# All pooling products run ahead of the eight turns, over two PSUM banks

## The chip, the cores and the metric

The kernel runs on one core of one Trainium2 chip. The metric is the device time of one execution in microseconds. The core's engines have one queue each: TensorE (PE; its weight loads are listed as PEld) multiplies from SBUF into PSUM, VectorE (DVE) and ScalarE (ACT) read PSUM and work on SBUF, GpSimd (POOL) and SyncE (SP) here mostly issue transfers. PSUM has 8 banks of 512 float32 columns.

## The reference

One decoder layer is computed for a prompt of 256 tokens and for 8 sequences with 4 new tokens each, all in float32. What matters for the change:

```python
z = _rms_norm(x, ln1_w) @ w_in          # q | k | v | u, 1024 columns each
# 16 heads of 64 from q, k, v: three dilated windows, merged by their softmax denominators
# pooling from u: four groups of 256 channels, trailing windows 2, 4, 8, 16
for gi, w in enumerate(POOL_WINDOWS):
    win_sum = cs[:, POOL_BUF + 1:POOL_BUF + 1 + L, sl] - cs[:, POOL_BUF + 1 - w:POOL_BUF + 1 - w + L, sl]
    cnt = jnp.minimum(pos + 1, w).astype(jnp.float32)[None, :, None]
    parts.append(win_sum / cnt - uf[..., sl])
d = jnp.stack(parts, axis=2)
y = jnp.einsum('nlgc,gce->nlge', d, w_pool.astype(jnp.float32)).reshape(n, L, C)
y = y * pool_scale.astype(jnp.float32)
x = x + concat(attn, y) @ w_o           # then the mixture of experts
```

## The kernel before

The program gives every engine a list of its own; the order within an engine is the order of the code, and engines wait for each other on counted semaphores. The stages are: norm and input projection (to 338 us of the profile), during which the scores of the 8 sequences against their cached keys are also made; the eight **turns**; the output projection, the router and the experts. All matrix products are issued by the helper `mm`, so they all stand under line 738 in the profile; transposes stand under lines of their own (884, 974).

A turn `i` handles one pair of prompt heads, the cached values of sequence `i`, and in between a part of the pooling. On TensorE (loop from L944) it goes: `head_scores(i)`, the scores of a head pair into banks 2 and 3; `windows(i)`, pooled differences of 128 channels into bank 7 by multiplying u with a constant matrix (four products); the first half of the value products of sequence i (`outputs`, bank 4); `turn_heads(i + 1)`, the next pair's queries and keys into bank 6; the second half of the value products; the **flips** (L964 to L967), which turn the normalised probabilities PP into banks 0 and 1; from turn 2 on `group_map(i - 2)`, two products of the pooling's linear map, into bank 7; two transposes of the value products into bank 5 (L974); and the **prompt output** (L978 to L981), into bank 4. Maps 6 and 7 stand behind the loop (L982), ahead of the output projection.

Beside it VectorE (L1306) adds the bias to the scores (L1309), takes maxima (L1313, L1315), waits for the exponentials, takes reciprocals (L1317) and scales the probabilities (L1320), which the flips wait for. ScalarE (L650) copies the windows out of bank 7 into `dT` (L654), computes four exponentials (L659), copies the next pair's heads (L641, L642), then the value products (L665), the flipped probabilities (L667, the prompt output waits for it), a map (`pool_out`, L647) and the prompt output (L671). Bank 7 is the only bank of the pooling: each of its 16 products waits for the eviction of the one ahead.

SyncE loads the values two sequences ahead in two buffers, each set when the value products of the turn two before it are done (`o_done`, L398). The output projection's first weights are issued at L404; the second half of them waits for all maps (`y_done`, L403), and so does the routing table (L413).

Of the kernel before, what the change touches and what calls it, by code (L numbers as in the profile page):

```python
# [20 lines left out]
ACT = mybir.ActivationFunctionType  # L21
AX = mybir.AxisListType

P = 128
# [4 lines left out]
TOK = SEQ + NS  # L29
# [136 lines left out]
def hybrid_layer(nc, a, o):  # L166
    ctx = ExitStack()
    with ctx:
        build(nc, a, o, ctx)


def build(nc, a, o, ctx):
# [3 lines left out]
    def sem(name):  # L176
        return ctx.enter_context(nc.semaphore(name))
# [15 lines left out]
    PS = ctx.enter_context(nc.psum_tensor("PS", [P, 8, TILE], F32))  # L193

    hT = HT[:, :].rearrange("p (c t) -> p c t", t=TOK)
# [6 lines left out]
    pscale = small[:, 160:168]  # L202
# [24 lines left out]
    dT = [zTs, ring[:, 3, 3 * AW:3 * AW + 2 * TOK].rearrange("p (c t) -> p c t", t=TOK)]  # L227
# [6 lines left out]
    wpool = ring[:, 5, 1792:3840].rearrange("p (g c e) -> p g c e", g=4, c=2)  # L234
# [40 lines left out]
    scored, sm_in, sm_exp, sm_norm, sm_turned, ptn_moved, ptm_moved = (  # L275
        sem(n) for n in ("scored", "sm_in", "sm_exp", "sm_norm", "sm_turned", "ptn_moved", "ptm_moved"))
# [3 lines left out]
    d_done, d_moved, y_done, y_moved = (sem(n) for n in ("d_done", "d_moved", "y_done", "y_moved"))  # L280
# [45 lines left out]
    def k_landed(n):  # L326

        return sum(64 if m % 2 else 16 for m in range(n % 3, n + 1, 3))

    TURN_BANKS = (6, 7, 0, 1)  # L330
    FIRST_BANKS = (7, 0, 1, 2)
    block = ctx.enter_context(nc.Block())
# [209 lines left out]
    def _(act):  # L542
# [51 lines left out]
        for g in range(32):  # L594
            i, q = g // 8, g % 8
# [42 lines left out]
        def heads_turned(i):  # L638

            act.wait_ge(pT, i + 1)  # L640
            act.activation(qT, PS[:, 6, 0:256], ACT.Copy, scale=SCALE).then_inc(qk_moved, 1)  # L641
            act.activation(kT, PS[:, 6, 256:512], ACT.Copy).then_inc(qk_moved, 1)  # L642

        def pool_out(k):

            act.wait_ge(y_done, k + 1)
            act.activation(hT[:, 8 + k, :], PS[:, 7, 0:TOK], ACT.Identity, scale=pscale[:, k:k + 1]).then_inc(y_moved, 1)  # L647

        heads_turned(0)
        for i in range(PAIRS):  # L650
            act.wait_ge(d_done, i + 1)
            if i >= 4:
                act.wait_ge(y_done, 2 * (i // 2) - 2)
            act.activation(dT[i // 2 % 2][:, i % 2, :], PS[:, 7, 0:TOK], ACT.Copy).then_inc(d_moved, 1)  # L654
            act.wait_ge(p_negmax, i + 1)
            for par in range(2):
                for q, (c0, c1) in enumerate(((0, 128), (128, 384))):
                    n = 2 * par + q
                    act.activation(PP[:, par, c0:c1], PP[:, par, c0:c1], ACT.Exp, bias=stat[:, 68 + n:69 + n],  # L659
                                   accum_out=stat[:, 76 + n:77 + n]).then_inc(p_exp, 1)  # L660
            if i + 1 < PAIRS:
                heads_turned(i + 1)
            act.wait_ge(o_done, i + 1)
            act.wait_ge(sOT, i)
            act.activation(OS, PS[:, 4, 0:256], ACT.Copy).then_inc(os_moved, 1)  # L665
            act.wait_ge(pPT, i + 1)
            act.activation(PPT, PS[:, 0:2, 0:384], ACT.Copy).then_inc(ppt_moved, 1)  # L667
            if i >= 2:
                pool_out(i - 2)
            act.wait_ge(pO, i + 1)  # L670
            act.activation(hT[:, i, 0:SEQ], PS[:, 4, 256:512], ACT.Copy).then_inc(po_moved, 1)  # L671
        for k in range(6, 8):
            pool_out(k)

        act.wait_ge(root_in, 7)
        for n in range(4 * 4 + 3):
# [59 lines left out]
    def _(pe):  # L736
        def mm(out, lhsT, rhs, start, stop):
            return pe.matmul(out, lhsT, rhs, start=start, stop=stop, skip_group_check=True)  # L738
# [7 lines left out]
        for n in range(12):  # L746
            k, g = n // 4, n % 4
# [5 lines left out]
            for q in range(4):  # L753
                c = 4 * g + q
                ins = pe.transpose(PS[:, TURN_BANKS[n % 4], q * m:(q + 1) * m], x_rows[0:m, k, c * P:(c + 1) * P],  # L755
                                   eye[0:m, 0:m])
# [130 lines left out]
        def head_scores(i):  # L887

            pe.wait_ge(qk_moved, 2 * i + 2)
            if i:  # L890
                pe.wait_ge(s_added, 2 * i)
            for c, (k0, k1) in enumerate(((0, 128), (128, 384))):
                for par in range(2):
                    r = slice(64 * par, 64 * par + 64)
                    ins = mm(PS[:, 2 + par, k0:k1], qT[r, c * P:(c + 1) * P], kT[r, 0:k1 - k0], True, True)
            ins.then_inc(pS, 1)

        def windows(i):

            g, ch = i // 2, i % 2  # L900
            if i:
                pe.wait_ge(d_moved, i)
            if i >= 3:
                pe.wait_ge(y_moved, i - 2)
            u0 = 3 * AW + g * GW + ch * P
            bank = PS[:, 7, :]
            mm(bank[:, 0:256], z[:, 0, u0:u0 + P], c_pool[:, g * 256:(g + 1) * 256], True, False)
            mm(bank[:, 128:256], z[:, 1, u0:u0 + P], c_pool[:, 1024 + g * 128:1152 + g * 128], False, True)
            mm(bank[:, 256:288], state[:, g * GW + ch * P:g * GW + (ch + 1) * P],
               c_pool[0:DEC_B * BUF, 1536 + g * 32:1568 + g * 32], False, False)  # L910
            mm(bank[:, 256:288], z[0:NS, 2, u0:u0 + P],
               c_pool[0:NS, 1664 + g * 32:1696 + g * 32], False, True).then_inc(d_done, 1)

        def group_map(k):

            g, eh = k // 2, k % 2
            pe.wait_ge(d_moved, min(k + 3, 8))
            if k >= 6:
                pe.wait_ge(y_moved, k)
            for ch in range(2):  # L920
                ins = mm(PS[:, 7, 0:TOK], wpool[:, g, ch, eh * P:(eh + 1) * P], dT[g % 2][:, ch, :], ch == 0, ch == 1)
            ins.then_inc(y_done, 1)

        def outputs(b, slots):
# [16 lines left out]
        turn_heads(0)  # L941
        pe.wait_ge(pool_in, 32)
        pe.wait_ge(state_in, 16)
        for i in range(PAIRS):  # L944
            head_scores(i)
            windows(i)
            if i == 0:
                pe.wait_ge(ptn_moved, 1)
                pe.wait_ge(o_zero, 1)
                pe.wait_ge(vn_in, 64)  # L950
            pe.wait_ge(v_in[i % 2], 96 * (i // 2 + 1))
            if i:
                pe.wait_ge(os_moved, i)
                pe.wait_ge(po_moved, i)
            outputs(i, (6, 0, 1, 2))
            if i + 1 < PAIRS:
                turn_heads(i + 1)
            outputs(i, (7, 3, 4, 5)).then_inc(o_done, 1)
            pe.wait_ge(p_norm, 2 * i + 2)
            if i:  # L960
                pe.wait_ge(ppt_moved, i)
            else:
                pe.wait_ge(zT_moved, 2 + 32)
            for par in range(2):  # L964
                for n in range(3):
                    ins = mm(PS[:, par, n * P:(n + 1) * P], PP[:, par, n * P:(n + 1) * P], flip, True, True)
            ins.then_inc(pPT, 1)  # L967
            if i >= 2:
                group_map(i - 2)
            pe.wait_ge(os_moved, i + 1)  # L970
            if i:
                pe.wait_ge(ot_moved, i)
            for half in range(2):
                ins = pe.transpose(PS[:, 5, half * P:(half + 1) * P], OS[:, half * P:(half + 1) * P], eye)  # L974
            ins.then_inc(sOT, 1)
            pe.wait_ge(ppt_moved, i + 1)
            for par in range(2):
                v0 = 2 * AW + i * P + 64 * par  # L978
                mm(PS[64 * par:64 * par + 64, 4, 256:512], z[:, 0, v0:v0 + 64], PPT[:, par, 0:256], True, False)
                ins = mm(PS[64 * par:64 * par + 64, 4, 384:512], z[:, 1, v0:v0 + 64], PPT[:, par, 256:384], False, True)  # L980
            ins.then_inc(pO, 1)  # L981
        for k in range(6, 8):  # L982
            group_map(k)

        pe.wait_ge(po_moved, PAIRS)
        pe.wait_ge(y_moved, 8)
        pe.wait_ge(ot_moved, DEC_B)
# [24 lines left out]
        for k, (t0, m) in enumerate(CHUNKS):  # L1012
            ins = pe.transpose(PS[0:m, 6, k * 20:(k + 1) * 20], LG[:, t0:t0 + m], eye[0:20, 0:20])
# [5 lines left out]
        for n, parts in enumerate((((tri, 0),), ((ones, 0), (tri, 1)), ((ones, 0), (ones, 1), (tri, 2)),  # L1019
                                   ((ones, 0), (ones, 1), (ones, 2)))):  # L1020
            for q, (m, k) in enumerate(parts):
                ins = mm(PS[:, 7, 4 * n:4 * n + 4], m, oh[k], q == 0, q == len(parts) - 1)
# [154 lines left out]
    def _(dve):  # L1177
# [16 lines left out]
        for n in range(12):  # L1194
# [3 lines left out]
            dve.tensor_tensor(hT[:, 4 * g:4 * g + 4, t0:t0 + m],  # L1198
                              PS[:, TURN_BANKS[n % 4], 0:4 * m].rearrange("p (c t) -> p c t", c=4),
                              ln1T[:, 4 * g:4 * g + 4].unsqueeze(2).to_broadcast([P, 4, m]),  # L1200
# [430 lines left out]
```

## Time and profile before

| | us |
|---|---|
| median of 3 runs | 1140.13 |
| lowest, highest run | 1136.99, 1141.19 |
| the profiled execution | 1137.56 |
| its span, first to last instruction | 1135.8 |
| TensorE busy in the span | 987.0 (87%) |
| VectorE, ScalarE busy | 271.2, 142.4 |

The page and the views below come from the one profiled execution; times in them count from the start of its span. A busy time of TensorE is modelled at its end, so the length of a step is best read from its start to the start of the next one. The granted clock (PEclk) is 1.00 at 2.4 GHz and 0.50 at 1.2 GHz; a mean in between is a stretch in which it changed.

### The profile page before, as it was taken

Reading aid. Unit: us, or ns where it says so; the run is one execution under the profiler, and the core shown is the slowest. Engines: PE = TensorE matmul, PEld = TensorE weight load, DVE = VectorE, ACT = ScalarE, POOL = GpSimd, SP = SyncE. Lnnn points to the kernel's source line nnn. Section 1 sums busy time; section 2 is a strip of 40 time slices with the busy share of each in tenths; the row PEclk is TensorE's granted clock in tenths of the full one; section 3 lists DMA queues with packets and bytes.
Section 4 is the critical chain, followed back from the end, with each engine's and each line's share of the span. In section 5 each row is a group of like instructions: output and inputs, shape, how many; then the busy total and the mean of one; then the engine's idle time right before and its main releaser. Section 6 shows DMA issues by size and latency. Waiting matters only on the chain.

```text
span 1135.8 us, 11423 instructions
## 1 busy us (share of the span) xinstructions
PE 987.0 (87%) x4851; PEld 584.3 (51%) x4851; DVE 271.2 (24%) x398; ACT 142.4 (13%) x326; POOL 19.4 (2%) x38
## 2 busy tenths in 40 slices
PE   4999969989999999999959788976798888978795
PEld 3777748867776667777735223322233223323232
DVE  3006977663043330010152001100011000200011
ACT  3011101111113440011120010001000000000000
POOL 0000000000000000000000000000000000000000
PEclk9999979999998999999979989989998889989898
DMA  9745897945828996455383999999999999999990
GB/s 351 251 150 190 298 364 279 319 170 208 264 87 307 358 357 245 148 202 186 119 326 122 411 387 411 392 401 400 390 407 385 410 387 401 396 395 410 387 386 39
DMA packets 126661, 343.47 MB, mean 302 GB/s; under 512 B 5181, under 2 KB 8439, under 8 KB 116391
## 3 DMA queue, kind: packets, MB, share of 16 engines
q1 hardware_dynamic: 108895, 296.19, 69.4%
q10 hardware_dynamic: 15408, 34.02, 8.2%
q0 software_dynamic: 2304, 12.48, 2.8%
q8 instruction: 42, 0.69, 0.2%
q14 instruction: 12, 0.10, 0.0%
HBM read 330.52 MB, written 11.98 MB: 302 GB/s over the span
## 4 chain that ended last, share of the span: by engine, by line
PE 65%; DMA 25%; SPq 4%; DVE 3%; issue 1%; ACT 1%; ACTq 0%; POOL 0%; DVEq 0%; POOLq 0%
PE PS L738 61%; DMA ring<-in_w_up 13%; DMA X<-in_cache_k 4%; SPq L428 4%; DMA ring<-in_w_gate 4%; DMA ring<-in_w_down 4%; PE PS L768 1%; DMA X<-in_x_prompt 1%; PE PS L804 1%; PE PS L995 1%; DVE HT L1484 0%; PE PS L755 0%; DVE Z L1484 0%; DVE HT L1198 0%; ACT zT L568 0%
## 5 line engine op out<-in xcount | busy, mean ns | idle before, releaser
L738 PE MATMUL PS<-HT,ring 128*128 128x288 f32 x1536 | 384.9, 410 | 1.0 <-issue 0.6
L738 PEld LDWEIGHTS PS<-HT,ring 128*128 128x128 f32 x1536 | 290.4, 191 | 83.0 <-issue 4.9
L738 PE MATMUL PS<-ring,Z 128*64 128x512 f32 (+2 forms) x1072 | 252.6, 614 | 49.5 <-DMA ring<-in_w_up 22.9
L738 PEld LDWEIGHTS PS<-ring,Z 128*64 128x64 f32 (+2 forms) x1072 | 91.4, 146 | 201.1 <-issue 200.2
L738 PE MATMUL PS<-ring,HT 128*64 128x512 f32 x512 | 125.0, 647 | 24.4 <-DMA ring<-in_w_up 10.4
L738 PEld LDWEIGHTS PS<-ring,HT 128*64 128x64 f32 x512 | 44.4, 149 | 101.0 <-issue 101.0
L568 ACT ACTIVATE zT<-PS 128x288 f32<-128x288 f32 x48 | 19.7, 410 | 375.8 <-PE PS L738 360.8
L738 PE MATMUL PS<-Z,X 128*128 128x256 f32 x160 | 44.7, 411 | 9.3 <-DVE Z L1484 3.8
L1484 DVE TENSOR_TENSOR HT<-PS,small 128x512 f32<-128x512 f32 x24 | 16.6, 691 | 140.9 <-PE PS L738 140.9
L1543 DVE TENSOR_TENSOR Z<-Z,PS 128x512 f32<-128x512 f32 x8 | 5.5, 687 | 178.2 <-PE PS L738 178.2
L738 PEld LDWEIGHTS PS<-Z,X 128*128 128x128 f32 x160 | 28.7, 196 | 32.6 <-issue 16.2
L1484 DVE TENSOR_TENSOR Z<-PS,small 128x512 f32<-128x512 f32 x16 | 11.1, 691 | 138.3 <-PE PS L738 138.3
L1248 DVE TENSOR_TENSOR ring<-ring 128x3072 f32<-128x3072 f32 x11 | 36.9, 3351 | 4.0 <-DMA ring<-q_scr 2.2
L1250 DVE TENSOR_REDUCE SF<-ring 128x48 f32<-128x3072 f32 x11 | 36.9, 3353 | 0.4
L721 ACT ACTIVATE Z<-PS 128x512 f32<-128x512 f32 x32 | 19.1, 597 | 136.7 <-PE PS L738 136.7
L738 PE MATMUL PS<-ring,X 128*16 128x256 f32 (+1 forms) x464 | 31.5, 392 | 0.0
L738 PE MATMUL PS<-Z 128*128 128x512 f32 (+2 forms) x70 | 31.3, 593 | 0.0
L1348 DVE TENSOR_SCALAR X<-PS,small 128x288 f32<-128x288 f32 x16 | 8.2, 515 | 84.9 <-PE PS L995 84.9
L715 ACT ACTIVATE Z<-PS 128x512 f32<-128x512 f32 x8 | 4.8, 597 | 173.9 <-PE PS L1074 173.9
L1214 DVE TENSOR_TENSOR X<-Z 32x1024 f32<-32x1024 f32 (+1 forms) x4 | 7.0, 1743 | 78.7 <-ACT Z L603 78.7
L768 PE MATMUL PS<-eye,zT 128*128 128x128 f32 x144 | 23.9, 275 | 1.0 <-ACT zT L568 1.0
L804 PE MATMUL PS<-eye,X 128*128 128x128 f32 x64 | 9.8, 303 | 15.5 <-DMA X<-in_cache_k 15.5
(202 smaller groups left out, 532.8 us busy)
## 6 DMA issues: line engine op xcount, KB each, us to landing
ring<-in_w_gate SPq DMA_DIRECT2D x32, 2048.0 KB, 19.4
ring<-in_w_up SPq DMA_DIRECT2D x32, 2048.0 KB, 19.6
ring<-in_w_down SPq DMA_DIRECT2D x32, 2048.0 KB, 18.9
ring<-in_w_in ACTq DMA_DIRECT2D x12, 2048.0 KB, 13.5
ring<-in_w_o SPq DMA_DIRECT2D x8, 2048.0 KB, 11.3
ring<-in_cache_v SPq DMA_DIRECT2D x8, 1536.0 KB, 7.7
ring<-in_cache_v SPq DMA_DIRECT2D x32, 384.0 KB, 8.6
ring<-in_cache_k SPq DMA_DIRECT2D x24, 384.0 KB, 6.4
```

The costliest lines, as they stand in the source:

```text
L428: sp.dma_start(ring[:, s + e, :].rearrange("p (c n) -> p c n", n=TILE), w[e].rearrange("a (c p) n -> p (a c) n", p=P)[:, half * 8:half * 8 ...
L568: act.activation(zTs[:, q % 2, :], PS[:, q % 2, 0:TOK], ACT.Copy).then_inc(zT_moved, 1)
L721: act.activation(OUT[k % 2][:, q * TILE:(q + 1) * TILE], PS[:, 3 + q, :], ACT.Copy).then_inc(out_moved, 1)
L738: return pe.matmul(out, lhsT, rhs, start=start, stop=stop, skip_group_check=True)
L768: ins = pe.transpose(PS[0:m, 2 + k, (q % 4) * P:(q % 4 + 1) * P], zTs[:, q % 2, t0:t0 + m], eye)
L804: ins = pe.transpose(PS[:, 6 + pair // 4, (pair % 4) * P:(pair % 4 + 1) * P], near_k[:, pair * P:(pair + 1) * P], eye)
L995: ins = pe.transpose(PS[:, 6 + c % 2, t0:t0 + m], z[0:m, k, c * P:(c + 1) * P], eye[0:m, 0:m])
L1214: did(dve.tensor_tensor(tmp.rearrange("p (c n) -> p c n", n=AW), v, v, ALU.mult))
L1248: step(dve.tensor_tensor(tile, tile, q_tile[b % 2].unsqueeze(1).to_broadcast([P, SLOT3, AW]), ALU.mult))
L1250: dve.tensor_reduce(SF[:, s0:s0 + SLOT3, b * H:(b + 1) * H], tile.rearrange("p s (h d) -> p s h d", d=HD), AX.X, ALU.add).then_inc(k_used, 1)
L1348: dve.tensor_scalar(x1T[:, c, :], PS[:, 6 + c % 2, 0:TOK], ln2T[:, c:c + 1], None, ALU.mult).then_inc(x1_moved, 1)
L1484: dve.tensor_tensor(HTG[n][:, 2 * j:2 * j + 2, :], PS[:, bank, :].rearrange("p (c t) -> p c t", c=2), ln2T[:, 2 * j:2 * j + 2].unsqueeze(2 ...
```

## The change

All pooling products, eight windows ("d") and eight maps ("y"), are taken out of the loop and run ahead of it, in a fixed order, alternating between banks 7 and 5. A product waits for the eviction of the one two steps ahead of it. Ahead of the first, TensorE waits for ScalarE's copy out of bank 5 (`ptn_moved`), and ahead of the turns for all eight map evictions. ScalarE evicts in the same order, ahead of its own loop. The turns keep scores, value products, flips and outputs.

```diff
+    POOL_SEQ = [("d", 0), ("d", 1), ("d", 2), ("d", 3), ("y", 0), ("y", 1), ("d", 4), ("d", 5), ("y", 2), ("y", 3),
+                ("d", 6), ("d", 7), ("y", 4), ("y", 5), ("y", 6), ("y", 7)]
+    POOL_BANKS = (7, 5)
...
         heads_turned(0)
+        for n, (what, k) in enumerate(POOL_SEQ):
+            bank = PS[:, POOL_BANKS[n % 2], 0:TOK]
+            if what == "d":
+                act.wait_ge(d_done, k + 1)
+                act.activation(dT[k // 2 % 2][:, k % 2, :], bank, ACT.Copy).then_inc(d_moved, 1)
+            else:
+                act.wait_ge(y_done, k + 1)
+                act.activation(hT[:, 8 + k, :], bank, ACT.Identity, scale=pscale[:, k:k + 1]).then_inc(y_moved, 1)
         for i in range(PAIRS):
-            act.wait_ge(d_done, i + 1)
-            if i >= 4:
-                act.wait_ge(y_done, 2 * (i // 2) - 2)
-            act.activation(dT[i // 2 % 2][:, i % 2, :], PS[:, 7, 0:TOK], ACT.Copy).then_inc(d_moved, 1)
             act.wait_ge(p_negmax, i + 1)
...
-            if i >= 2:
-                pool_out(i - 2)
...
-        for k in range(6, 8):
-            pool_out(k)
...
+        def bank_free(n):
+
+            if n >= 2:
+                what, k = POOL_SEQ[n - 2]
+                pe.wait_ge(d_moved if what == "d" else y_moved, k + 1)
...
-        def group_map(k):
+        def group_map(k, n):
 
             g, eh = k // 2, k % 2
-            pe.wait_ge(d_moved, min(k + 3, 8))
-            if k >= 6:
-                pe.wait_ge(y_moved, k)
+            bank_free(n)
+            pe.wait_ge(d_moved, 2 * g + 2)
...
+        pe.wait_ge(ptn_moved, 1)
+        for n, (what, k) in enumerate(POOL_SEQ):
+            (windows if what == "d" else group_map)(k, n)
+        pe.wait_ge(y_moved, 8)
         for i in range(PAIRS):
             head_scores(i)
-            windows(i)
             if i == 0:
-                pe.wait_ge(ptn_moved, 1)
...
-            if i >= 2:
-                group_map(i - 2)
...
-        for k in range(6, 8):
-            group_map(k)
```

## Rows read from the trace of the kernel before

**Rows 1.** The page, part 4: the chain that ended last, by engine

```profile
PE 65%; DMA 25%; SPq 4%; DVE 3%; issue 1%; ACT 1%; ACTq 0%; POOL 0%; DVEq 0%; POOLq 0%
```

**Rows 2.** Busy time by stretch (engines, granted clock, DMA share, GB/s), ahead of the experts

```profile
600.00:601.00 1.00, 1.00 (x6) 0.89 (x5) 0.83 (x2) 0.00 (x0) 0.00 (x0) 1.00 0.00 0
```

**Rows 3.** Timeline (start, length, engine, line, operation), TensorE where the turns begin

```profile
338.61 0.97 PE L738 MATMUL PS<-eye,Z 128*128 128x128 f32 x4 [1.63 <-ACT Z L603]
...
339.38 0.63 PE L884 MATMUL PS<-eye,Z 128*128 128x128 f32 x2
...
342.43 1.65 PE L738 MATMUL PS<-ring,Z 128*128 128x256 f32 x4
...
344.84 3.61 PE L738 MATMUL PS<-ring,X 128*16 128x256 f32 x32
```

**Rows 4.** Stretches where the clock fell and came back; last, a timeline row

```profile
338.00:340.00 2.00, 1.39 (x6) 1.00 (x6) 0.27 (x1) 1.53 (x3) 1.15 (x3) 0.73 1.01 360
349.00:350.00 1.00, 1.00 (x13) 0.68 (x16) 0.00 (x0) 0.29 (x2) 0.00 (x0) 0.92 0.00 0
...
239.00:240.00 1.00, 1.00 (x3) 0.71 (x3) 0.96 (x2) 0.88 (x2) 0.00 (x0) 0.53 0.83 319
...
236.00 1.31 PE L804 MATMUL PS<-eye,X 128*128 128x128 f32 x7 [4.54 <-DMA X<-in_cache_k]
```

**Rows 5.** Timeline of a steady turn, from the flips of turn 2 to those of 3

```profile
371.56 1.60 PE L738 MATMUL PS<-eye,SF 128*128 128x128 f32 x12
...
373.00 1.14 PE L738 MATMUL PS<-zT,ring 128*128 128x288 f32 x4
...
373.98 0.38 PE L974 MATMUL PS<-eye,X 128*128 128x128 f32 x2
...
374.29 0.88 PE L738 MATMUL PS<-QK,Z 128*64 128x256 f32 x8
...
375.10 0.93 PE L738 MATMUL PS<-X 64*128 64x128 f32 x8
...
375.95 0.92 PE L738 MATMUL PS<-ring,Z 128*128 128x256 f32 x4
...
377.28 1.92 PE L738 MATMUL PS<-ring,X 128*16 128x256 f32 x32
...
380.48 1.03 DVE L1320 TENSOR_TENSOR SF<-SF,stat 128x256 f32<-128x256 f32 x2
...
381.84 1.60 PE L738 MATMUL PS<-eye,SF 128*128 128x128 f32 x12
```

**Rows 6.** Timeline of turn 1: flips, then the prompt output

```profile
361.51 1.60 PE L738 MATMUL PS<-eye,SF 128*128 128x128 f32 x12
...
364.01 0.88 PE L738 MATMUL PS<-QK,Z 128*64 128x256 f32 x8 [0.68 <-ACT QK L667]
```

**Rows 7.** Busy time by stretch: turn 1 and turn 3

```profile
354.76:364.82 10.06, 9.38 (x111) 6.17 (x109) 3.79 (x10) 4.38 (x14) 0.00 (x0) 1.00 0.96 366
...
375.10:385.37 10.27, 10.27 (x114) 6.87 (x112) 3.79 (x10) 4.88 (x15) 0.00 (x0) 1.00 0.95 362
```

**Rows 8.** Turn 7: its scores on the timeline, then the chain of work

```profile
416.20 0.93 PE L738 MATMUL PS<-X 64*128 64x128 f32 x8
...
421.59 1.04 DVE SF L1320 x2
...
422.67 2.58 PE PS L738 x16
```

**Rows 9.** Timeline behind turn 7: last prompt output, its eviction, map 7, the projection

```profile
425.40 0.88 PE L738 MATMUL PS<-QK,Z 128*64 128x256 f32 x8
...
426.33 0.38 ACT L671 ACTIVATE HT<-PS 128x256 f32<-128x256 f32 x1 [0.55 <-PE PS L738]
...
428.13 1.21 PE L738 MATMUL PS<-ring 128*128 128x288 f32 x4 [0.68 <-ACT HT L647]
...
429.97 15.76 PE L738 MATMUL PS<-HT,ring 128*128 128x288 f32 x64 [0.64 <-issue]
```

More of the change, by code:

```diff
@@ L642, in heads_turned @@
             act.activation(kT, PS[:, 6, 256:512], ACT.Copy).then_inc(qk_moved, 1)
-        def pool_out(k):
-            act.wait_ge(y_done, k + 1)
-            act.activation(hT[:, 8 + k, :], PS[:, 7, 0:TOK], ACT.Identity, scale=pscale[:, k:k + 1]).then_inc(y_moved, 1)
         heads_turned(0)
+        for n, (what, k) in enumerate(POOL_SEQ):
[6 more added lines that the diff above has]
+                act.activation(hT[:, 8 + k, :], bank, ACT.Identity, scale=pscale[:, k:k + 1]).then_inc(y_moved, 1)
         for i in range(PAIRS):
-            act.wait_ge(d_done, i + 1)
-            if i >= 4:
-                act.wait_ge(y_done, 2 * (i // 2) - 2)
-            act.activation(dT[i // 2 % 2][:, i % 2, :], PS[:, 7, 0:TOK], ACT.Copy).then_inc(d_moved, 1)
             act.wait_ge(p_negmax, i + 1)
@@ L896, in head_scores, with windows @@
             ins.then_inc(pS, 1)
-        def windows(i):
+        def bank_free(n):
+            if n >= 2:
+                what, k = POOL_SEQ[n - 2]
+                pe.wait_ge(d_moved if what == "d" else y_moved, k + 1)
+        def windows(i, n):
             g, ch = i // 2, i % 2
[L901 to L904, printed above, removed]
+            bank_free(n)
             u0 = 3 * AW + g * GW + ch * P
-            bank = PS[:, 7, :]
+            bank = PS[:, POOL_BANKS[n % 2], :]
             mm(bank[:, 0:256], z[:, 0, u0:u0 + P], c_pool[:, g * 256:(g + 1) * 256], True, False)
@@ L912, in windows @@
                c_pool[0:NS, 1664 + g * 32:1696 + g * 32], False, True).then_inc(d_done, 1)
-        def group_map(k):
+        def group_map(k, n):
             g, eh = k // 2, k % 2
-            pe.wait_ge(d_moved, min(k + 3, 8))
-            if k >= 6:
-                pe.wait_ge(y_moved, k)
+            bank_free(n)
+            pe.wait_ge(d_moved, 2 * g + 2)
             for ch in range(2):
-                ins = mm(PS[:, 7, 0:TOK], wpool[:, g, ch, eh * P:(eh + 1) * P], dT[g % 2][:, ch, :], ch == 0, ch == 1)
+                ins = mm(PS[:, POOL_BANKS[n % 2], 0:TOK], wpool[:, g, ch, eh * P:(eh + 1) * P], dT[g % 2][:, ch, :],
+                         ch == 0, ch == 1)
             ins.then_inc(y_done, 1)
```

## The prediction

> **What bounds the kernel now.** I first read the chain of work that ended last on the profile page: TensorE holds 65% of it and transfers 25% [rows 1]. The transfers belong to the expert stage. What the reader is to see next is whether that later stage can swallow a shift made here. Just ahead of the experts the transfer engines stand still, at 0 GB/s [rows 2]: every ring slot is full and the next weights wait for TensorE to free one. So the expert stage starts when TensorE lets it, and a microsecond won or lost in the turns stays won or lost at the end.
>
> Then I read the timeline of the stretch that the change touches. It begins with the transposes of head pair 0, at 338.61 and 339.38, which end at 340.01 [rows 3], and it ends with the first matmul of the output projection at 429.97 [rows 9]. That is 89.96 us, and the change alters nothing ahead of it and nothing behind it. A steady turn lasts 10.28 us, from the flips of one turn at 371.56 to those of the next at 381.84 [rows 5]. In it TensorE is busy without a gap, 10.27 of 10.27 us [rows 7], which looks like a TensorE bound. The point of the whole case is that this is only half true. The softmax of the turn runs beside TensorE on VectorE and ScalarE: it starts with the scores (375.10) and ends with VectorE's last scaling at 380.48 + 1.03 = 381.51, and the flips start at 381.84. The two ways to the flips are nearly of one length. Turn 7 shows it bare: it has no next heads to transpose, TensorE is early, and the flips at 422.67 start right behind VectorE's scaling, which began at 421.59 and took 1.04 us [rows 8].
>
> **The change part by part.**
>
> *Pool-window products leave the turn.* They take 1.33 us of TensorE, 375.95 to 377.28 [rows 5], between scores and value products. What is left for TensorE between the scores and the flips is 0.85 us of scores (375.10 to 375.95) and 4.56 us of value products and next heads (377.28 to 381.84), 5.41 us. The softmax chain of the turn needs 422.67 - 416.20 = 6.47 us from the start of the scores to the flips [rows 8], and no operation of it is removed: what VectorE reads, ScalarE's four exponentials and the two scalings are the same. ScalarE's eviction of the window product ends before the chain needs ScalarE, so its removal shortens nothing. The flips therefore come 6.47 us behind the scores, where they came 381.84 - 375.10 = 6.74 behind them: 0.27 us gained of 1.33. What is late next is the softmax.
>
> *Group maps leave the turn.* One takes 0.98 us, 373.00 to 373.98 [rows 5], in turns 2 to 7, between the flips and the prompt output. The prompt output waits for ScalarE's copy of the flipped probabilities. With a map, flips to prompt output take 374.29 - 371.56 = 2.73 us [rows 5]; turn 1, which has none, takes 364.01 - 361.51 = 2.50 us, and TensorE stands idle 0.68 us for that copy [rows 6]. So 0.23 of 0.98 us is gained. From prompt output to the next scores it stays 0.81 us (374.29 to 375.10).
>
> A turn after the change: 6.47 + 2.50 + 0.81 = 9.78 us, against 10.28, for all eight.
>
> *The tail goes.* Behind turn 7 maps 6 and 7 ran alone in one bank, each followed by its eviction: from the start of map 7 at 428.13 to the projection at 429.97 is 1.84 us [rows 9]. After the change the projection waits for the eviction of the last prompt output only. That output started at 425.40 and its eviction ended at 426.33 + 0.38 = 426.71 [rows 9]; with 0.04 us for the release, as at the flips of turn 7 (422.67 - 421.59 - 1.04) [rows 8], that is 1.35 us from output to projection.
>
> *Sixteen products come ahead.* They start where the first heads end, 340.01 [rows 3]. The wait that is moved ahead of them is for ScalarE's copy of the sequences' probabilities out of bank 5. I cost it at nothing: it is next on ScalarE behind the copy of the projection that released TensorE at 338.61 [rows 3], so it has 1.4 us for one copy; if it took longer, the first product would wait for the rest. At full clock they cost 8 x 1.33 + 8 x 0.98 = 18.48 us. With two banks the eviction of one product lies beside the next: a map with its eviction takes 1.84 us where the map is 0.98 us, so 0.86 us of eviction must fit into the next product, which is 0.98 us or longer. I cost it at nothing; without that cover it is 0.86 us a step. Behind the last map the new wait for all eight evictions stands ahead of the scores and of everything queued on TensorE: 0.86 us, exposed, once. VectorE waits for those scores, ScalarE for VectorE.
>
> *The clock.* The stretch starts at 1.2 GHz: the granted clock falls to a mean of 0.73 in 338 to 340, after TensorE stood idle, and in the kernel before it came back only in 349 to 350 (0.92 there, so at about 349.16) [rows 4]. At that level the first window product took 344.84 - 342.43 = 2.41 us [rows 3] for 1.33, 1.81 times as long. At another such place, work that resumed at 236.00, it was back at 239.94 (0.53 in 239 to 240) [rows 4]: 3.94 us. There TensorE worked through once it had resumed, as it will here from 338.61 on; ahead of turn 0 it paused again, for the copies of the first heads. So I take the row of 236.00 as the nearer one: back at 338.61 + 3.94 = 342.55, 2.54 us slow, a loss of 2.54 x (1 - 1/1.81) = 1.14 us. The ends are no loss at all, and 9.15 us slow with a loss of 4.1.
>
> *Queues.* SyncE issues the second half of the output projection's weights without waiting for the pooling. Those loads are needed half a stage later, so nothing is gained. The next values are issued when a turn's value products end, as before, and the first two sets land beside the pooling.
>
> **The sum.** Scores of turn 0 start at 340.01 + 18.48 + 1.14 + 0.86 = 360.49. The projection starts 7 x 9.78 + 6.47 + 2.50 + 1.35 = 78.78 us later, at 439.27, where it started at 429.97 [rows 9]: 9.3 us later. In other words 20.5 us are put ahead of the turns, and of the 89.96 us about 11.2 come back. The profiled execution took 1137.56 us (span 1135.8), 2.57 us under the median of 1140.13. The forecast is 1146.9 for an execution like it, **1149.4** against the median.
>
> **The rivals.**
>
> *TensorE alone bounds the turns (not slower).* Then a turn loses both products whole: 10.28 - 1.33 - 0.98 = 7.97 us. The projection starts 8 x 7.97 - 0.81 + 1.35 = 64.3 us after 360.49, at 424.8, 5.2 us earlier: 1134.9. For it speaks the gapless TensorE of the steady turns [rows 7]; against it the waits of turns 1 and 7 [rows 6, 8]. It decides from a turn of 9.78 - 9.3 / 8 = 8.6 us down, and the softmax would have to lose 1.2 us for that. 6%.
>
> *The clock falls in the thinned turns.* TensorE will idle about 1.06 us for the softmax and 0.7 us for the copy in every turn. Turn 1 of the kernel before has the second of these idles (9.38 us busy of 10.06) and keeps 1.00 [rows 7]. A turn at 1.2 GHz would need 5.41 x 1.81 = 9.8 us to the flips instead of 6.47, and with flips and outputs some 5 us more. With half of the turns slow that is 20 us: 1170. 10%. The Trainium skill, in "TensorE: Matmul & The Clock Gate", section "A second HAM failure mode: psum-queue depth-cycling", tells of a kernel that cycles through PSUM banks, where short idles between groups of matmuls made the clock go down and up. By that rule this rival is the outcome; the trace so far disagrees, with 1.00 in every turn that has such idles.
>
> *The eviction isn't hidden ahead of the turns.* Each of the 16 steps then takes 0.86 us more: 13.8 us, 1163. It needs the two banks to act as one; nothing in the trace shows that. 5%.
>
> *The values become the bound.* The transfer engines are busy 0.95 of a steady turn at 362 GB/s [rows 7]. If that rate can't rise, turns stay at 10.28 us: up to 8 x 0.5 = 4 us more, 1153.5. Double buffering leaves a set a turn and a half to land, against it. 5%.
>
> *The change doesn't do what it says:* both queues show all sixteen steps ahead of the loop, so I give it nothing.
>
> **How the numbers follow.** The forecast has 72%, the rivals 26%, 2% are left. The forecast's own ends: no clock loss gives 8.2 us, the long one 12.3; added to the lowest and highest run (1136.99, 1141.19) these are 1145.2 and 1153.5. The range reaches down a little for a shorter turn, and up for the values and for part of the steps unhidden: 1144 to 1157. A measurement of this kernel can tell about 0.5%, 5.7 us, from no change. Slower by more than that: the forecast but for a few in a hundred near the bound, the clock, the eviction and the values, 0.88. Within it: the TensorE-bound rival and that lower edge, 0.09. Faster: 0.03.
>
> **What would show it.** In the changed kernel: sixteen products from about 340 to 360, the clock back near 342.5; turns of 9.8 us, each with TensorE idle about 1 us ahead of the flips, ended by VectorE's scaling, and 0.7 us ahead of the prompt output, ended by ScalarE; no products between turn 7 and the projection, which starts near 439. Turns clearly under 9 us, or a granted clock under 1.00 in them, would prove this wrong.

## The result: 14 us slower, and the profile after

The changed kernel takes 1152.8 us, median of 4 runs (1151.2 to 1154.5), where the kernel before takes 1138.82 (4 runs). The ratio is 1.0122, 95% interval 1.0093 to 1.015. Forecast were 1149.4 us and a range of 1144 to 1157. The profiled execution took 1154.5 us, its span is 1152.7.

The page's chain that ended last, by engine; beside [rows 1] VectorE has grown from 3 to 5% and ScalarE from 1 to 3%, at TensorE's cost: the softmax is on the path now.

```profile
PE 62%; DMA 25%; DVE 5%; SPq 3%; ACT 3%; issue 1%; ACTq 0%; POOL 0%; DVEq 0%; POOLq 0%
```

A turn of the changed kernel, on the timeline (start, length, engine, line, operation, idle ahead of it and what ended it), to be read beside [rows 5] and [rows 6]:

```profile
380.47 1.60 PE L736 MATMUL PS<-eye,SF 128*128 128x128 f32 x12 [0.98 <-DVE SF L1318]
...
382.98 0.88 PE L736 MATMUL PS<-QK,Z 128*64 128x256 f32 x8 [0.68 <-ACT QK L669]
...
383.79 0.93 PE L736 MATMUL PS<-X 64*128 64x128 f32 x8
...
389.17 1.03 DVE L1318 TENSOR_TENSOR SF<-SF,stat 128x256 f32<-128x256 f32 x2
390.25 0.86 PEld L736 LDWEIGHTS PS<-eye,SF 128*128 128x128 f32 x7 [1.48 <-DVE SF L1318]
```

Flips to flips is 390.25 - 380.47 = 9.78 us, to the hundredth what was forecast. TensorE idles 0.98 us until VectorE's scaling ends and 0.68 us until ScalarE's copy of the flipped probabilities ends. Scores to flips are 6.46 us, flips to prompt output 2.51. The granted clock is 1.00 through the turn, with TensorE busy 8.12 of 9.78 us, where it was 10.27 of 10.27 [rows 7]. Busy time by stretch (engines, granted clock, DMA share, GB/s):

```profile
383.72:393.50 9.78, 8.12 (x104) 4.98 (x100) 3.79 (x10) 3.86 (x13) 0.00 (x0) 1.00 0.98 366
```

The end of turn 7 stands beside [rows 9]: the projection follows the last prompt output after 443.03 - 441.66 = 1.37 us.

```profile
441.66 0.88 PE L736 MATMUL PS<-QK,Z 128*64 128x256 f32 x8 [0.68 <-ACT QK L669]
442.59 0.38 ACT L671 ACTIVATE HT<-PS 128x256 f32<-128x256 f32 x1 [0.99 <-PE PS L736]
...
443.03 1.24 PE L736 MATMUL PS<-HT,ring 128*128 128x288 f32 x4 [0.49 <-ACT HT L671]
```

The loss is in the new stage. Its timeline: the first heads behind TensorE's pause, first product, first maps, last maps, first scores:

```profile
337.96 0.97 PE L736 MATMUL PS<-eye,Z 128*128 128x128 f32 x4 [1.63 <-ACT Z L606]
...
339.15 1.49 PE L736 MATMUL PS<-ring,Z 128*128 128x256 f32 x4
...
348.62 3.83 PE L736 MATMUL PS<-zT,ring 128*128 128x288 f32 x8
...
361.46 2.10 PE L736 MATMUL PS<-ring 128*128 128x288 f32 x8
364.16 0.93 PE L736 MATMUL PS<-X 64*128 64x128 f32 x8 [0.59 <-ACT HT L655]
```

It takes 364.16 - 339.15 = 25.01 us; the forecast was 20.48. The same stretch by granted clock, beside [rows 4]:

```profile
338.00:340.00 2.00, 2.00 (x8) 1.79 (x9) 0.27 (x1) 1.48 (x3) 1.80 (x4) 0.57 0.83 285
351.00:352.00 1.00, 1.00 (x3) 0.69 (x3) 0.00 (x0) 0.44 (x1) 0.00 (x0) 0.54 0.00 0
352.00:353.00 1.00, 1.00 (x8) 0.86 (x6) 0.00 (x0) 0.50 (x1) 0.00 (x0) 1.00 0.00 0
```

The clock returned at about 351.92 (0.54 in 351 to 352), not at 342.55, though TensorE had worked without a pause since 337.96: 12.8 us of the stage ran at 1.2 GHz.

The projection starts 443.03 - 429.97 = 13.1 us later, and behind it nothing is swallowed: from there to the end of the span it is 709.7 us, against 705.8 before. The 3.9 us by which this one execution is longer there don't belong to the change: in another execution of the changed kernel (`again`, below) it is 706.9, and over the fourteen profiles of this document it lies anywhere between 705.4 and 709.7.

### The profile page after: what moved, and what is told of

It reads as the page before. It is cut to its first block, busy times and chain, and to the rows that moved or that the text cites. A ratio compares the mean times of both kernels' runs of the same rounds, so it can differ in the third digit from the quotient of the medians.

```text
span 1152.7 us, 11420 instructions
## 1 busy us (share of the span) xinstructions
PE 992.6 (86%) x4851; PEld 588.5 (51%) x4851; DVE 271.1 (24%) x398; ACT 141.5 (12%) x326; POOL 19.4 (2%) x38
## 4 chain that ended last, share of the span: by engine, by line
PE 62%; DMA 25%; DVE 5%; SPq 3%; ACT 3%; issue 1%; ACTq 0%; POOL 0%; DVEq 0%; POOLq 0%
PE PS L736 59%; DMA ring<-in_w_up 12%; DMA ring<-in_w_gate 6%; DMA X<-in_cache_k 4%; SPq L431 3%; DMA ring<-in_w_down 2%; PE PS L766 1%; ACT SF L661 1%; DMA X<-in_x_prompt 1%; DVE SF L1318 1%; DVE SF L1307 1%; DVE stat L1311 1%; PE PS L802 1%; PE PS L993 1%; ACT QK L669 1%
## 5 line engine op out<-in xcount | busy, mean ns | idle before, releaser
L736 PE MATMUL PS<-ring,Z 128*64 128x512 f32 (+2 forms) x1072 | 255.8, 619 | 47.0 <-DMA ring<-in_w_up 22.9
L736 PEld LDWEIGHTS PS<-ring,Z 128*64 128x64 f32 (+2 forms) x1072 | 93.8, 149 | 197.4 <-issue 195.6
L736 PE MATMUL PS<-ring,HT 128*64 128x512 f32 x512 | 126.2, 652 | 26.3 <-DMA ring<-in_w_up 12.3
L736 PE MATMUL PS<-eye,SF 128*128 128x128 f32 x118 | 16.1, 285 | 8.9 <-DVE SF L1318 8.9
```

## The experiments

Theory after this trace: the turns are as forecast, bound by the softmax; what was missed is the clock of the stage ahead of them. Rivals: the products or their evictions are slower than costed, the late return was chance, or something else bounds the thinned turns.

**The changed kernel again.** No edit.

> The changed kernel unchanged, for its spread. Theory (the late return of the clock belongs to the order of work): the granted clock stays at 0.50 from about 338 to about 352 again, the pooling stage takes about 25 us from its first product to the first scores, and the output projection starts about 13 us later than in the kernel before. Rival (the late return was chance in one execution): the clock comes back anywhere from 342 to 352, and the stage takes 20.5 to 25 us. Time by both: 1148 to 1155.

Measured: 1152.23 us, median of 6 (1146.34 to 1154.08), ratio 1.0108 (1.0076 to 1.0139). In its profile the clock is back at 352.98, and the stage takes 25.4 us. The late return is no accident of one trace:

```profile
352.00:353.00 1.00, 1.00 (x3) 0.71 (x3) 0.00 (x0) 0.00 (x0) 0.00 (x0) 0.51 0.00 0
```

But it isn't in every execution either, as far as times and mean clocks tell: two of the six runs took 1146.95 and 1146.34 us, with a granted clock of 0.956 and 0.955 over the whole execution; the other four took 1151.98 us or more, at 0.946 to 0.948.

**The clock held up.** Both kernels got four spare products in TensorE's pause ahead of the first heads:

```diff
+        for n in range(4):
+            mm(PS[:, 0, 0:256], eye, hT[:, n, 0:256], True, True)
         pe.wait_ge(z_moved, 3 + 24)
```

> The changed kernel with four spare 256-column products (identity times old activations, into a bank nobody reads) on TensorE in its pause of 1.6 us ahead of the first heads. Theory (the clock alone made the stage longer than predicted): the clock stays at 1.00, the stage takes 18.5 + 0.9 = 19.4 us instead of 25.0, and the time is about 5.5 us below the changed kernel's, about 1147. Rival (the products, their weight loads or the evictions made it longer): the clock stays up and the stage still takes over 23 us, time about 1152. Second rival (the pause isn't what lowers the clock): 0.50 as before, nothing changes.

> The kernel before with the same four spare products in the same pause. Theory: turn 0 runs at 1.00 and takes 10.1 us instead of 13.9, the first heads some 0.5 us less, the projection starts about 4.4 us earlier, time about 1134.5, ratio 0.996. Rival (turn 0 was long for another reason, such as values still landing): turn 0 stays at 13 us or more and the time doesn't move.

Changed kernel with them: 1148.01 us (6 runs, 1146.7 to 1148.69), ratio 1.0083 (1.0059 to 1.0106). The clock stays at 1.00, and the stage takes 359.40 - 340.19 = 19.21 us, where 18.48 + 0.86 = 19.34 were costed for full clock. The stretch that holds the pause, by granted clock:

```profile
338.00:340.00 2.00, 2.00 (x12) 1.44 (x10) 0.27 (x1) 2.00 (x4) 0.64 (x2) 1.00 0.97 363
```

And the timeline, first product and first scores:

```profile
340.19 0.89 PE L736 MATMUL PS<-ring,Z 128*128 128x256 f32 x4
...
359.40 0.93 PE L736 MATMUL PS<-X 64*128 64x128 f32 x8 [0.59 <-ACT HT L655]
```

So products and evictions cost what was said, and the clock alone made up 25.0 - 19.2 = 5.8 us.

Kernel before with them: 1134.39 us (12 runs, 1132.91 to 1136.5), ratio 0.9964 (0.9947 to 0.998). Turn 0 from scores to scores takes 350.23 - 340.17 = 10.06 us, as expected:

```profile
340.17 0.93 PE L738 MATMUL PS<-X 64*128 64x128 f32 x8 [0.84 <-ACT X L642]
...
350.23 0.93 PE L738 MATMUL PS<-X 64*128 64x128 f32 x8
```

Between the two kernels with the clock up lie 13.6 us. That is more than the forecast's 9.3, mainly because the forecast had credited the change with a full-clock turn 0 that the kernel before lacked [rows 4]; in its profile the changed kernel lost about 1 us more by a fall of the clock in turn 7 (below, under the rivals).

**Is it the softmax that bounds the thinned turn?** In both kernels the maxima were left out of the prompt's softmax; the scores are small enough to go without:

```diff
+        dve.memset(stat[:, 68:72], 0.0).then_inc(p_negmax, 1)
...
-            dve.wait_ge(s_added, 2 * i + 2)
-            for q, (c0, c1) in enumerate(((0, 128), (128, 384))):
-                did(dve.tensor_reduce(stat[:, 84 + q:87 + q:2], PP[:, :, c0:c1], AX.X, ALU.max))
-            settle()
-            dve.tensor_scalar(stat[:, 68:72], stat[:, 84:88], -1.0, None, ALU.mult).then_inc(p_negmax, 1)
...
-            act.wait_ge(p_negmax, i + 1)
+            act.wait_ge(p_negmax, 1)
+            act.wait_ge(s_added, 2 * i + 2)
```

> The changed kernel without the maxima in the prompt softmax (two reductions and a negation of VectorE in each turn; the exponentials take a bias of zero, the scores are small enough). Theory (the softmax chain of 6.47 us bounds the thinned turn): the chain loses about 1.2 us and the turn falls from 9.78 us to the next bound: 8.7 if that is TensorE (5.41 + 2.50 + 0.81), 9.4 if it is the values (3.67 MB at the 390 GB/s of the busiest stretches); time 3 to 8 us under the changed kernel's 1152. Rival (TensorE or its clock bounds the turn): turns stay at 9.78 and the time doesn't move.

> The kernel before without the maxima of the prompt softmax, as in the other kernel of that kind. Theory (with the pooling in the turn TensorE covers the softmax, by 0.27 us): a steady turn stays at 10.0 to 10.28 us, turn 7 loses 0.6 us, time within 3 us of before. Rival (the softmax bounds these turns too): about 1.2 us less in each, 10 us in all, 1129.

Changed kernel without them: 1141.53 us (10 runs), ratio 1.0032 (1.0008 to 1.0057), some 11 us under the changed kernel. Not all of that is the softmax: in the profile, from first scores to projection it is 437.43 - 365.67 = 71.8 us instead of 78.87, so the turns give 7.1 us. Most of the rest appears to be the clock of the stage ahead: seven of the ten runs have a mean granted clock of 0.952 to 0.960 (1140.36 to 1141.72 us), and only three, the profiled one among them, the 0.946 to 0.947 (1143.91 to 1149.14 us) that go with a late return in the changed kernel. Turn 1 takes 383.13 - 374.40 = 8.73 us, with no wait ahead of the flips; some later turns take up to 9.4, and there TensorE waits for values. Timeline of turn 1, and of the value products of a later turn:

```profile
374.40 0.93 PE L737 MATMUL PS<-X 64*128 64x128 f32 x8
...
379.81 1.60 PE L737 MATMUL PS<-eye,SF 128*128 128x128 f32 x12
...
383.13 0.93 PE L737 MATMUL PS<-X 64*128 64x128 f32 x8
...
411.46 1.92 PE L737 MATMUL PS<-ring,X 128*16 128x256 f32 x32 [0.59 <-DMA ring<-in_cache_v]
```

Kernel before without them: 1137.07 us (10 runs), ratio 0.9994 (0.997 to 1.0018), no change that can be told. A steady turn is 380.78 - 370.51 = 10.27 us as ever, TensorE busy throughout; only turn 7, which has no next heads, is shorter (flips to flips 417.38 - 408.08 = 9.30 us, where it was 10.00). The first heads on the timeline, then by stretch the time around them and a steady turn:

```profile
338.35 0.71 PE L739 MATMUL PS<-eye,Z 128*128 128x128 f32 x4 [1.63 <-ACT Z L603]
...
338.00:339.00 1.00, 0.65 (x5) 0.65 (x6) 0.33 (x2) 1.00 (x2) 0.42 (x1) 1.00 1.06 324
370.51:380.78 10.27, 10.27 (x114) 6.87 (x112) 2.60 (x7) 4.90 (x15) 0.00 (x0) 1.00 0.97 359
```

The same 1.2 us of VectorE's work are worth about 0.9 us a turn in the thinned turns (7.1 in eight) and nothing in a steady turn with the pooling in it. That shows what the prediction argued from turn 7. The first two lines have a second message: in this execution the clock did not fall at all behind the same pause of 1.63 us.

**What brings the clock back?** Eight spare products between the first heads and the pooling:

```diff
+        for n in range(8):
+            mm(PS[:, 0, 0:256], eye, hT[:, n, 0:256], True, True)
         pe.wait_ge(ptn_moved, 1)
         for n, (what, k) in enumerate(POOL_SEQ):
```

> The changed kernel with eight spare 256-column products (identity times old activations) between the first heads and the pooling, behind the fall of the clock. Theory (what TensorE runs decides when the clock returns, and the window products keep it low): it is back at 1.00 some 4 to 6 us after the first heads, the pooling then takes 19.4 us, and from the first heads to the first scores it is 25 to 27 us, as long as without the spare products or 1 us more. Rival (only the time since the pause counts): 0.50 until about 352 as before, 30 us or more, time 5 us over the changed kernel's.

1150.89 us (4 runs), but in its profile the clock had not fallen (1.00 in 338 to 340), so it tells nothing of a return. Three more kernels made the pause 1 us longer, by a wait for ScalarE's copy ahead of the first heads (`pe.wait_ge(ptn_moved, 1)`): alone, with the eight spare products, and with an order in which the maps follow their windows.

> The changed kernel with TensorE's pause ahead of the first heads made 1 us longer (it waits there already for ScalarE's copy out of bank 5), so that the clock falls in every execution. Theory (the spread of the changed kernel's runs, 1146 to 1154, comes from whether the clock falls in this pause): the granted clock is 0.50 from the first heads on and comes back 3 to 4 us after the first maps started, the stage takes 25 us, all runs lie at the slow end, about 1154. Rival (the spread has another place): runs still spread over 7 us.

> The same longer pause, and eight spare 256-column products behind the first heads, ahead of the pooling. Theory (what TensorE runs decides when the clock returns; the windows keep it low): it is back 4 to 6 us after the first heads, the pooling takes 19.4 us, from first heads to first scores it is 25 to 27 us against 26 to 27 without the spare products; time within 2 us of the kernel with the longer pause alone. Rival (only the time counts): back some 13 us after the heads, 30 us or more to the first scores, time 4 to 6 us above it.

> The same longer pause, with the maps of each group right behind its two windows (windows 0 and 1, maps 0 and 1, windows 2 and 3, ...). Theory (maps bring the clock back): the first maps start some 5 us earlier, at half clock, and the clock is back 3 to 4 us behind them, near 350; each group then waits 0.5 us for the eviction of its second window, 2 us in all; first scores about as early as with the longer pause alone, within 1.5 us. Rival (the order doesn't matter to the clock): back at the same time as there, first scores 2 us later.

Times: 1151.95 (1147.57 to 1156.74), 1153.46 (1150.47 to 1155.76) and 1152.68 us (1151.26 to 1153.86), 4 runs each, not to be told apart. The longer pause doesn't make the fall certain: the run with the other order kept 1.00 through a pause of 2.68 us and behind it, so what the order does to a low clock is untried. Its first heads, and the stretch around them:

```profile
341.31 0.68 PE L736 MATMUL PS<-eye,Z 128*128 128x128 f32 x4 [2.68 <-ACT X L638]
...
340.00:342.00 2.00, 0.69 (x6) 0.72 (x7) 0.27 (x1) 1.16 (x2) 1.50 (x3) 1.00 1.05 356
```

The profiles of the other two did fall, at about 339.9 and 339.3, and they do tell the theories apart. The longer pause alone, timeline of the first heads, the first maps and the first scores:

```profile
340.54 1.19 PE L736 MATMUL PS<-eye,Z 128*128 128x128 f32 x4 [2.67 <-ACT X L638]
...
351.42 4.21 PE L736 MATMUL PS<-zT,ring 128*128 128x288 f32 x8
...
368.05 0.93 PE L736 MATMUL PS<-X 64*128 64x128 f32 x8 [0.59 <-ACT HT L655]
```

The same kernel by stretch:

```profile
350.00:352.00 2.00, 2.00 (x8) 1.76 (x7) 0.00 (x0) 0.41 (x1) 0.00 (x0) 0.50 0.00 0
...
356.00:357.00 1.00, 1.00 (x6) 0.91 (x4) 0.00 (x0) 0.17 (x1) 0.00 (x0) 0.54 0.00 0
```

With the spare products, timeline of the first heads, the spare products and the first scores:

```profile
339.55 1.19 PE L736 MATMUL PS<-eye,Z 128*128 128x128 f32 x4 [2.67 <-ACT X L638]
...
340.96 4.48 PE L736 MATMUL PS<-HT,eye 128*128 128x256 f32 x16
...
364.41 0.93 PE L736 MATMUL PS<-X 64*128 64x128 f32 x8 [0.59 <-ACT HT L655]
```

And the stretch in which the clock returned:

```profile
342.00:343.00 1.00, 1.00 (x5) 0.80 (x4) 0.00 (x0) 0.00 (x0) 1.00 (x3) 0.65 0.97 373
```

Alone the clock is back at 356.92, 17 us after the fall and 5.5 us after the first maps began. With the spare products it is back at 342.70, 3.4 us after the fall and 1.7 us after they began. From the first heads to the first scores it is 27.5 us without the spare products (340.54 to 368.05) and 24.9 with them (339.55 to 364.41), although they take 4.3 us themselves. By these two profiles, time since the pause alone is not what decides. Without spare products the clock stayed down through all four first windows each time that it had fallen, and came back 3.3, 3.8, 3.5 and 5.5 us after the first maps began (the changed kernel, `again`, `after_nomax`, the longer pause alone).

**One bank.** The clock held up as above, and all sixteen products in bank 7:

```diff
-    POOL_BANKS = (7, 5)
+    POOL_BANKS = (7, 7)
...
-            if n >= 2:
-                what, k = POOL_SEQ[n - 2]
+            if n >= 1:
+                what, k = POOL_SEQ[n - 1]
```

> The changed kernel with the four spare products in the pause (clock held up) and all sixteen pooling products in bank 7, each waiting for the eviction of the one ahead. Theory (two banks hide the evictions, 0.86 us a step): the stage takes 32 us instead of 19.2, time 1161. Rival (the second bank brings nothing): 19 to 21 us, time 1148.

1169.48 us (4 runs, 1163.93 to 1174.03), ratio 1.026 (1.0211 to 1.031); the stage takes 43 us (340.61 to 383.60). At full clock a window's step is 344.38 - 342.48 = 1.90 us instead of 1.33, so a window's eviction exposes 0.57 us rather than 0.86; no map ran alone at full clock there. The rest is the clock: with a pause of 0.5 us at each step it fell near 346.92 and stayed down to the end of the stage. In turn 0, where TensorE first worked on without such pauses, it was back at 387.88. Timeline of two windows:

```profile
342.48 0.92 PE L736 MATMUL PS<-ring,Z 128*128 128x256 f32 x4 [0.50 <-ACT zT L652]
...
344.38 0.92 PE L736 MATMUL PS<-ring,Z 128*128 128x256 f32 x4 [0.50 <-ACT zT L652]
```

By stretch, where it fell and later:

```profile
346.00:347.00 1.00, 0.72 (x4) 0.68 (x5) 0.00 (x0) 0.22 (x1) 0.00 (x0) 0.96 1.01 394
...
360.00:370.00 10.00, 7.95 (x18) 5.25 (x19) 0.00 (x0) 1.73 (x4) 0.00 (x0) 0.50 0.00 0
```

**Toward a better kernel.** The pooling back in the turns, but without the tail: windows 0 and 1 ahead (`mix_warm`), or window 0 ahead and window i + 1 with map i in turn i (`spread_warm`), with the four spare products in both. The second also has three spare products in turn 7. Its core:

```diff
+        windows(0)
         for i in range(PAIRS):
             head_scores(i)
-            windows(i)
+            if i + 1 < PAIRS:
+                windows(i + 1)
+            else:
+                pe.wait_ge(y_moved, 7)
+                for n in range(3):
+                    mm(PS[:, 7, 0:256], eye, eye2[:, 0:256], True, True)
...
-            if i >= 2:
-                group_map(i - 2)
+            group_map(i)
```

> The kernel before with the four spare products, and with windows 0 and 1 alone ahead of the turns (banks 7 and 5), windows i + 2 in turn i and map i in turn i, so that no map is left behind turn 7. Theory (a product in a turn costs 0.2 to 0.3 us of its 1.0 to 1.3, since the softmax and the copy ahead of the prompt output cover the rest): turns of 10.28 us with both products, 10.0 without a window, no tail; 2.7 us ahead of the scores, part of it beside ScalarE's copies; the projection starts near 424.4, 5.5 us earlier than before, time about 1133.5. Rival (products in turns cost their whole length): six turns longer by 0.7 us or more than that, time at or above 1138.

> The kernel before with the four spare products in the pause, window 0 alone ahead of the turns, window i + 1 and map i in turn i, and three spare products in turn 7 in the place of its window. Theory (a product in a turn costs 0.2 to 0.3 us, the tail 3.2 us, and an idle of 2 us in turn 7 is what can lower the clock there): turns of 10.28 us, no tail, granted clock 1.00 through turn 7; the projection starts 84.8 us after the first heads, against 87.0 with the four spare products alone; time about 1132. Rival (the tail's work comes back as longer turns or a lower clock): 87 us, time about 1134.5.

`mix_warm`: 1134.45 us (12 runs), ratio 0.9964 (0.9948 to 0.9979), no better than the spare products alone. From first heads to projection it takes 426.26 - 339.07 = 87.2 us, as they do (87.0). Its turns are 10.28 us as forecast, but in turn 7, which has no window, TensorE idles 1.96 us and the clock falls; flips to prompt output then take 4.37 us instead of 2.73. Timeline of those flips:

```profile
420.51 2.78 PE L742 MATMUL PS<-eye,SF 128*128 128x128 f32 x12 [1.96 <-DVE SF L1325]
```

And the stretch from them to the prompt output:

```profile
420.51:424.88 4.37, 4.37 (x18) 3.76 (x18) 0.00 (x0) 0.92 (x2) 0.00 (x0) 0.61 0.49 179
```

`spread_warm`: 1133.46 us (12 runs, 1129.8 to 1135.07), ratio 0.9965 (0.9944 to 0.9986). First heads to projection take 424.07 - 339.58 = 84.5 us, where 84.8 were expected, and its turn 7 idles 0.48 us at a clock of 1.00. The 2.5 us that it gains there can't be told from the spare products alone in the whole time; in its profile the stages behind the projection take 709.1 us, where they took 706.0 in `before_warm`. Both are about 0.35% faster than the kernel before, as `before_warm` is.

## Why the prediction was right or wrong

| step | predicted | after | clock held up |
|---|---|---|---|
| first product to first scores | 20.48 | 25.01 | 19.21 |
| a turn | 9.78 | 9.78 | 9.78 |
| scores to flips | 6.47 | 6.46 | 6.46 |
| first scores to projection | 78.78 | 78.87 | 79.99 |
| projection later than before | 9.3 | 13.1 | |

- **The turns: right.** Of a window's 1.33 us in a turn 0.28 come back (forecast 0.27), and of a map's 0.98 us 0.22 (0.23). The maxima left out, once with and once without the pooling in the turn, show that the softmax is what takes the place of TensorE.
- **The tail and the nothing that is swallowed behind it: right.** 1.37 us for 1.35, and the stages behind the projection only moved.
- **Two banks hide the evictions: right.** 19.21 us at full clock for 19.34. The price of one bank, the rival's, was overrated as a wait (0.57 us for a window, not 0.86), and its cost in clock was left out.
- **The clock: the term that was mis-sized.** 1.14 us were taken, from the resumption at 236.00 as the nearer row; the upper end was 4.1 us, from the 349.16 of turn 0. Measured are 5.8 us, beyond that end. The choice rested on TensorE working without pause, and it did; what was overlooked is that the row at 236 had the input projection's products behind it (from 237.32 on), and the new stage begins with four windows. The nearer row was turn 0, where the clock had also stayed down under busy TensorE for 8 us (340.85 to 349.16), so that its second pause does not explain the late return. This term makes up all of the 3.8 us by which the projection starts later than forecast: 5.8 - 1.1 = 4.7, less 0.9 by which the stage began earlier (339.15 for 340.01; 0.65 of it because the first heads themselves began earlier in this execution, 337.96 for 338.61).
- **The number: right in part by luck.** The projection starts 13.1 us later, which is beyond the 12.3 of the forecast's own upper end. The time lay within the range all the same, because the spread of the runs before had been added to that end (1141.19 + 12.3 = 1153.5), and beyond it room for the values and for unhidden steps, which cost nothing here.
- **The rival with a falling clock in the thinned turns** came true in a small part: it never fell in turns 0 to 6 of the profiled executions, but behind the idle of 1.96 us in turn 7 it fell in three of them (`after_warm`, `after_dense`, `mix_warm`). In five others it stayed at 1.00 behind an idle of 1.90 to 1.97 us in the same place (the changed kernel, `again` and the three with the longer pause). In `after_warm` it took 437.92 - 434.39 = 3.53 us from flips to output instead of 2.51, which is most of the 1.1 us by which the last column has more from scores to projection. The Trainium skill ("TensorE: Matmul & The Clock Gate", section "A second HAM failure mode: psum-queue depth-cycling") tells of a kernel in which short idles between groups of matmuls made the clock go down and up. The one-bank kernel agrees in part: the clock fell under pauses of 0.5 us, but then it stayed down for 37 us. Turns 0 to 6 don't agree, at 1.00 with idles of 0.98 and 0.68 us.
- **The values** are the next bound, as that rival had it, but only once the softmax is shorter: turns of up to 9.4 us in the kernel without maxima.

The two stretches on which the readings of the clock rest: one within turn 0 of the kernel before, TensorE busy throughout at 0.50, and the flips of turn 7 in `after_warm`.

```profile
346.00:347.00 1.00, 1.00 (x16) 0.40 (x12) 0.00 (x0) 1.00 (x6) 0.00 (x0) 0.50 1.02 402
```

```profile
434.39:437.92 3.53, 3.05 (x15) 2.65 (x15) 0.38 (x2) 0.81 (x1) 0.00 (x0) 0.55 1.04 385
```

**Open:** what decides in which execution the clock falls behind a pause of 1.6 us. With one and the same pause it fell in the kernel before, in the changed kernel, in `again` and in `after_nomax`, and not in `before_nomax` and `after_dense`; a pause of 2.68 us left it up once. That a low clock stays low while windows run is supported by four profiles and, in one, by the spare products, but a stage that begins with maps wasn't seen with the clock down. Nor is it windows alone: turn 0 of the kernel before had one window, and stayed down under its value products too.

## What to carry to other kernels

Work that lies in another engine's shadow is nearly free: moving 2.3 us of it out of a turn gained 0.5 us there, and it cost its whole length where nothing stood beside it. Before moving it, look for the one turn that lacks a part of it (here turn 1 and turn 7): that turn already shows how long all the others will be. And cost a stage at the clock at which it will run, from a row with the same kind of work behind the same kind of pause; if a short pause ahead of it can be filled with spare products, try that first. Here it gained 4 to 5 us in either kernel (1138.82 to 1134.39 and 1152.8 to 1148.01), and neither of the two other orders added anything that can be told.

## What had not been expected of the hardware

- TensorE, busy without a gap, stayed at 1.2 GHz for 13.7 us (338.26 to 351.92) and, with the longer pause, for 16.4 us (340.54 to 356.92); in the one profile with eight 256-column spare products ahead of the windows it was back at 2.4 GHz 1.7 us after these began.
- Behind one and the same pause of 1.6 us the clock fell in four profiled executions and not in two others, and behind 2.68 us it stayed up once.
- In a stage with a pause of 0.5 to 0.6 us at every step it was down for 37 us (346.92 to the first scores at 383.60), maps included, and it came back 4.3 us after the scores, where those pauses ended.
